# Order of the products and of the evacuation in eight projection chunks of the second layer

### Which function is being tuned?

```python
def moba_mixer(x, w_in, w_out):
    B, S, _ = x.shape
    q, k, v = jnp.split(x @ w_in, 3, axis=-1)
    shp = (B, S, C_HEADS, HEAD_DIM)
    o = moba_attention(q.reshape(shp), k.reshape(shp), v.reshape(shp))
    return o.reshape(B, S, -1) @ w_out
```

### What was edited?

For chunks 4 to 11 TensorE runs the wide products of the first half, the wide products of the second half, then the narrow products of the first and of the second half. ScalarE's copy and VectorE's add of the first half of a chunk move from the chunk's second slot to the first slot of the next chunk, ahead of those of the second half. Chunks 2 and 3 stay as they were.

```diff
--- before.py
+++ after.py
@@ -722,12 +722,12 @@
             split_hi_half(L1_IN + 3 + AHEAD, 0)
             for s in range(SLOTS1):
                 q, half = FILL1[s]
+                if half == 0 and 5 <= q <= 12:
+                    evac_l1(q - 1, 0)
                 if half == 0 and 4 <= q <= 12:
                     evac_l1(q - 1, 1)
                 if s == 0:
                     split_hi_half(L1_IN + 3 + AHEAD, 1)
-                if half == 1 and q < 12:
-                    evac_l1(q, 0)
                 if s in CV_AT:
                     evac_moba_hi(CV_AT[s])
                 if s in CT_AT:
@@ -1108,12 +1108,12 @@
             add_qk(3, 0)
             for s in range(SLOTS1):
                 q, half = FILL1[s]
+                if half == 0 and 5 <= q <= 12:
+                    add_qk(q - 1, 0)
                 if half == 0 and 4 <= q <= 12:
                     add_qk(q - 1, 1)
                 if s == 0:
                     split_lo(L1_IN + 3 + AHEAD)
-                if half == 1 and q < 12:
-                    add_qk(q, 0)
                 if s in CV_AT:
                     evac_moba_lo(CV_AT[s])
                 if s - 1 in CL_AT:
@@ -1708,11 +1708,43 @@
                     for part in range(2):
                         fill_in(q, half, part)
 
+            def fill_pair(q, half, part):
+
+                c = L1_IN + q
+                if L1_WHAT[q][0] == "v":
+                    def hi(j, ks):
+                        rows_hi(use_bank(q, j), c % RING, j, ks)
+
+                    def lo(j):
+                        return rows_lo(use_bank(q, j), c % RING, j)
+                else:
+                    def hi(j, ks):
+                        for k in ks:
+                            at = (j * KT + k) * P
+                            mm(use_bank(q, j)[:], whi[:, c % RING, at:at + P],
+                               hTs[:, k].rearrange("p j s -> p (j s)"), start=(k == 0), stop=False)
+
+                    def lo(j):
+                        return half_lo(use_bank(q, j), c % RING, j * KT * P)
+                if (half, part) == (0, 0):
+                    chunk(c)
+                    use_free(q, 0)
+                    hi(0, range(6))
+                elif (half, part) == (0, 1):
+                    hi(0, range(6, KT))
+                    use_free(q, 1)
+                    hi(1, range(4))
+                elif (half, part) == (1, 0):
+                    hi(1, range(4, KT))
+                else:
+                    lo(0).then_inc(qk_done, 1)
+                    lo(1).then_inc(chunk_used, 1)
+
             def fill_l1(q, half, part):
 
                 c = L1_IN + q
                 if q < 12:
-                    fill_in(q, half, part)
+                    fill_pair(q, half, part)
                     return
                 q -= 12
                 if part == 0:
```

### What did one profiled run look like?

One profiled execution on the slowest core, in us unless ns is written; L12 is line 12 of the kernel. 1 busy time (PEld: TensorE's weight loads), 2 busy tenths in 40 slices (PEclk: granted clock), 3 DMA queues, 4 the chain that ended last, 5 costly groups with the idle time before them and its releaser, 6 DMA issues.

```text
span 596.9 us, 9597 instructions
## 1 busy us (share of the span) xinstructions
PE 589.0 (99%) x3355; PEld 506.2 (85%) x3355; DVE 424.1 (71%) x697; ACT 342.4 (57%) x645; POOL 26.6 (4%) x49
## 2 busy tenths in 40 slices
PE   8999999999999999999999999999999999999995
PEld 7988888888888888888888888888888888888885
DVE  5699877877766556655887888768677566665637
ACT  6776986466555544554556767645566455555420
POOL 1011111200000000000010000002000000000000
PEclk9999999999999999999999999999999999999999
DMA  8855437376675565564457543652767655555301
GB/s 315 261 182 191 142 128 252 115 260 218 226 228 184 189 206 182 180 205 141 144 141 267 191 139 120 203 203 88 240 208 240 215 191 173 184 180 190 141 1 70
DMA packets 30112, 109.43 MB, mean 183 GB/s; under 512 B 3376, under 2 KB 3376, under 8 KB 29952
## 3 DMA queue, kind: packets, MB, share of 16 engines
q1 hardware_dynamic: 28512, 102.77, 52.2%
q0 software_dynamic: 1568, 6.23, 3.5%
HBM read 107.94 MB, written 1.05 MB: 183 GB/s over the span
## 4 chain that ended last, share of the span: by engine, by line
PE 94%; DMA 2%; DVE 2%; ACT 1%; issue 0%; DVEq 0%; SPq 0%; ACTq 0%
PE bank L1153 24%; PE bank L1245 24%; PE bank L1159 13%; PE bank L1695 5%; PE bank L1523 3%; PE bank L1699 3%; PE bank L1146 2%; PE bank L1223 2%; PE bank L1198 2%; PE bank L1199 2%; PE bank L1205 2%; PE bank L1340 1%; PE bank L1527 1%; PE bank L1502 1%; PE bank L1331 1%; DMA raw<-stream_in 1%
## 5 line engine op out<-in xcount | busy, mean ns | idle before, releaser
L753 DVE TENSOR_TENSOR wboth<-raw,wboth 128x1024 fp32r<-128x1024 f32 x190 | 225.3, 1223 | 43.4 <-ACT wboth L377 42.4
L377 ACT CAST wboth<-raw 128x1024 fp32r<-128x1024 f32 x190 | 191.5, 1047 | 16.3 <-DMA raw<-stream_in 15.2
L1153 PE MATMUL bank<-hTs,wboth 128*128 128x512 f32 x640 | 152.2, 390 | 0.0
L1245 PE MATMUL bank<-wboth,oThi 128*128 128x512 f32 x468 | 150.0, 392 | 0.0
L1153 PEld LDWEIGHTS bank<-hTs,wboth 128*128 128x128 f32 x640 | 118.8, 188 | 23.7
L1245 PEld LDWEIGHTS bank<-wboth,oThi 128*128 128x128 f32 x468 | 87.9, 188 | 18.3 <-issue 0.7
L1245 PE MATMUL bank<-wboth,oTlo 128*128 128x512 f32 x234 | 91.3, 390 | 0.0
L1159 PEld LDWEIGHTS bank<-hTs,wboth 128*128 128x128 f32 x640 | 81.9, 191 | 3.0
L1159 PE MATMUL bank<-hTs,wboth 128*128 128x256 f32 x640 | 83.2, 283 | 0.0
L1245 PEld LDWEIGHTS bank<-wboth,oTlo 128*128 128x128 f32 x234 | 44.0, 188 | 8.1
L654 ACT COPY kT<-bank 128x256 f32<-128x256 f32 x40 | 14.8, 371 | 62.7 <-PE bank L1159 62.7
(11 more groups left out here) (189 smaller groups left out, 635.7 us busy)
## 6 DMA issues: line engine op xcount, KB each, us to landing
raw<-stream_in SPq DMA_DIRECT2D x190, 512.0 KB, 5.0
qT<-ln_rows_in POOLq DMA_DIRECT2D x8, 512.0 KB, 5.0
kT<-stream_in SPq DMA_DIRECT2D x2, 512.0 KB, 5.3
v<-xT_in SPq DMA_DIRECT2D x2, 512.0 KB, 5.2
h<-x_in POOLq DMA_DIRECT2D x1, 1024.0 KB, 5.2
out<-h SPq DMA_DIRECT2D x4, 256.0 KB, 2.1
dist<-consts_in POOLq DMA_DIRECT2D x1, 384.0 KB, 3.7
ukv<-w_uk_in POOLq DMA_DIRECT2D x1, 256.0 KB, 7.1
```

The lines of the kernel that those rows point to most:

```text
L377: nc.scalar.copy(whi[:, c % RING, j * HW:(j + 1) * HW], raw[:, c % RAW, j * HW:(j + 1) * HW]).then_inc(whi_ready, 1)
L753: nc.vector.tensor_tensor(wlo[:, c % RING, cols], raw[:, c % RAW, cols], whi[:, c % RING, cols].bitcast(F32), ALU.subtract).then_inc(wlo_r ...
L1153: mm(dst[:], whi[:, slot, off + k * P:off + (k + 1) * P], hTs[:, k].rearrange("p j s -> p (j s)"), start=(k == 0), stop=False)
L1245: last = mm(bank[4 + 2 * t + a][:], o[:, kts[j], t * P:(t + 1) * P], w[:, c % RING, j * D + a * 512:j * D + (a + 1) * 512], start=(start a ...
```

### How fast was the old version?

| | |
|---|---|
| time, median of 3 runs | 599.46 us (599.01 to 599.63) |
| the profiled execution | 598.65 us, span 596.9 us |
| PE busy | 589.0 us (99%) |
| PE weight loads busy | 506.2 us (85%) |
| DVE busy | 424.1 us (71%) |
| ACT busy | 342.4 us (57%) |
| granted TensorE clock, mean | 0.999 |

### What did the forecast say?

The prediction took TensorE to bound the changed stretch, 99% busy over the span. It summed 3.0 + 1.6 + 1.4 + 0.4 - 0.2 = 6.2 us of loss and forecast 605.6 us, range 602.4 to 607.8.

### What happened to the run time?

The kernel now needs 1.1% more time.

The kernel became slower: 605.87 us (median of 6 runs, 604.44 to 606.42) against 599.11 us (now six runs of it, 598.86 to 599.63), a ratio of 1.0111, 95% interval 1.0101 to 1.0121. That is 6.8 us. The profiled execution took 605.87 us, with a span of 604.1 us and a mean clock of 0.994.

What follows compares the result with a forecast made beforehand.

Steps and rivals of the forecast that it cites:

- a gain of 0.2 us: In TensorE's reordered products, fewer switches between wide and narrow ones were to give back at most 0.2 us in all.
- The products themselves cost the same: On TensorE, per slot: eight wide products still take 1.70 us and eight narrow ones 1.13 us, in either order.
- The bank of the first half is wanted eight wide products into the next chunk, and is late only behind the softmax: In the changed chunks, bank wanted 1.70 us into the next chunk; trouble only where ScalarE and VectorE lag behind the softmax.
- The sizes of the waits: TensorE waits of 3.0 us in chunk 5, 1.6 and 1.4 in the second and third softmax groups, 0.4 at out projection.
- Nothing comes back later: After the waits: none of the lost time is made good, since later scores start from TensorE; 0 us back.
- The way to the other side: Ahead of the softmax, ScalarE and VectorE catch up by a slot; waits vanish, fewer switches remain: 599.2 us; faster 0.04.

### Why was the prediction right, and which term it missed?

The kernel became slower by 6.8 us because TensorE waits for PSUM banks in three of the eight changed chunks, and because its clock fell behind the longest of these waits. The copy of a chunk's first half now stands behind a softmax in ScalarE's program: that of chunk 4 began at 332.57 us, though the half was complete near 328, and TensorE stood until 333.44. Chunk 10 waits for the same reason; in chunk 8 VectorE's add comes late, behind its own part of the softmax. The direction, the mechanism of the waits and their places were predicted; 605.6 us was forecast and 605.87 measured. The agreement is in part luck. The waits came out 0.9 us smaller than reckoned, 1.55 us of slower products were not in the sum at all, and a gain of 0.2 us was 0.05. What is left, 6.2 us forecast against 6.8 measured, was narrowed to 0.3 in the final time by a starting point of 599.4 us, where six runs gave 599.11.

- **The products themselves cost the same.** Predicted: equal, with at most 0.2 us back for fewer switches. Measured: outside the three chunks with waits, the stretch from the first changed chunk to the output projection is 0.05 us shorter, so even that was generous.
- **The bank of the first half is wanted eight wide products into the next chunk, and is late only behind the softmax.** So it was predicted. The trace after shows loads idle for 2.95, 1.40 and 1.29 us in chunks 5, 8 and 10, each ended by VectorE's add, and no such wait in the other changed chunks but 0.33 us at the output projection. With chunks 4, 7 and 9, whose first halves are the late ones, left as they were and five chunks changed, the kernel took 599.58 us beside 599.0 for the kernel before (interval of the ratio 0.9999 to 1.0018): the three waits were gone and no loss is clear of noise. That is the main cause shown. Copy and add moved alone cost 2.5 us (601.46 us), and the products reordered alone cost 10.2 us (609.23 us), there with banks late in chunk 8 and at the output projection.
- **The sizes of the waits.** Predicted 3.0, 1.6, 1.4 and 0.4 us. By the starts of the chunks the first three cost 2.79, 1.24 and 1.16 us; the last was an idle of 0.33 us. Together they are 5.5 us where 6.4 had been reckoned. The step that was mis-sized took the idle time of the weight loads, which start before the products, for the time lost, and in chunk 8 took VectorE's add to run where one ran before (2.91 us after the chunk's start, 352.60 - 349.69); it ran at 356.96, 2.62 us after it, with one add less in VectorE's slot ahead. The idle of the loads was more than the price in all three, as 1.29 us of idle for 1.16 us of time in chunk 10. That is no rule: with copy and add moved alone, where narrow products stand ahead of the wait, 1.78 us of idle cost 1.85 (7.45 us for chunk 5 against 5.60). The Trainium skill, "TensorE: Matmul & The Clock Gate", section "Architectural detail: the array is 16× 32×32, not 1× 128×128", says that TensorE's queue can pull weight loads ahead of running products. The trace agrees: at the first wait the loads idle for 2.95 us but the products for 2.52.
- **Nothing comes back later.** Predicted: a wait is not made good, as the later scores start from TensorE. It held: from the first changed chunk to the output projection the kernel is 6.69 us longer, and 6.8 at the end. The terms as measured, 2.79 + 1.24 + 1.16 + 0.33 of waits, 1.55 of slower products and 0.05 given back, make 7.0 us. From the first changed chunk to the end of the span the two profiled executions differ by 6.9 us (604.1 - 321.50 against 596.9 - 321.17); their spans differ by 7.2, since 0.33 us had already come ahead of that chunk.
- **The missing term: the clock.** The prediction reckoned the work behind a wait at full speed, and so put this term at nothing. Behind the first wait the granted clock was 0.68 for 5.36 us, and eight wide and 16 narrow products took 5.30 us where 3.75 would do: 1.55 us. With chunk 4 alone left as it was, the first wait and the slow stretch went together and the kernel took 601.89 us, 4.0 less. With copy and add moved but the products in the old order, that same wait was 1.78 us, the clock behind it stayed at 1.00, and the kernel took 601.46 us.
- **The way to the other side.** It was that ScalarE and VectorE, with an add less ahead of the softmax, catch up a whole slot, so that no wait is left. ScalarE gained 0.6 us: the copy behind the exponentials began 3.77 us after the start of chunk 5 (332.57 - 328.80), and 4.38 us before the change (332.84 - 328.46). The lag to make up was about 3 us.

### What carries over to other kernels?

When a copy out of a PSUM bank is moved, two things decide: when the bank is wanted again, and what stands ahead of the copy, and of the add behind it, in the programs of the engines that do them. Read the second from the trace at each place of the loop, as a mean over the chunks hides it: five of eight changed chunks here had no such wait, and three cost nearly everything. And price a long TensorE wait with the slower products behind it, which in this trace added half as much again to a wait of 2.8 us.

### What did the runs show of the hardware that was not expected?

The granted clock fell behind some waits and not behind others. Idle times of the loads of 1.29 to 1.40 us and of 1.78 us were followed by 1.00; those of 2.95, 2.85 and 3.79 us by means of 0.68, 0.67 and 0.50 over the next 5 us. No trace here has a wait between 1.78 and 2.85 us. At 0.50 TensorE is at the lower of its two levels, 1.2 GHz, for the whole stretch. Behind 2.95 and 2.85 us of idle loads the clock was still 1.00 for the first 0.6 us of products and fell then. The engine was 98% busy over the whole span, so a high mean did not keep the clock up behind a single wait. The Trainium skill, "TensorE: Matmul & The Clock Gate", section "What's actually happening", says that the gate is set by how busy the engine has been recently. The traces agree, with 0.68 behind 2.95 us of idle loads.

The fall may not come in every run. The fastest run with all eight chunks changed, 604.44 us, had a mean clock of 0.997, the others 0.994 to 0.996. The end of the span alone takes about 0.003 off the mean: TensorE has no products there, and in the last two windows of 3 us of the kernel after the clock is 0.89 and 0.50. So the fastest run, 1.4 us under the median, fits one in which the clock stayed up behind the first wait. That is an estimate from these figures; no trace of that run shows it.
